# Scalar engine tables loaded by hand, and one more tile in the first of two finishing passes

**Profile.** One profiled execution on the slowest core, in us unless ns is written; L12 is line 12 of the kernel. 1 busy time (PEld: TensorE's weight loads), 2 busy tenths in 40 slices (PEclk: granted clock), 3 DMA queues, 4 the chain that ended last, 5 costly groups with the idle time before them and its releaser, 6 DMA issues.

```text
span 2161.9 us, 15704 instructions
## 1 busy us (share of the span) xinstructions
PE 1217.1 (56%) x4932; PEld 542.4 (25%) x4932; DVE 1261.7 (58%) x2795; ACT 373.4 (17%) x1034; POOL 1169.8 (54%) x1197
## 2 busy tenths in 40 slices
PE   5898778474883365844446575455577322223553
PEld 2544343243331233311122231122332000000110
DVE  3344430776478977876664687666578566664001
ACT  1221310011131111211121131112103100002211
POOL 3012110241456774577767457776745777777773
PEclk9798988785896577876667786666878655566787
DMA  9211274484998999999999999999999999999997
GB/s 338 97 59 40 78 264 146 146 316 148 346 376 336 409 409 409 386 374 409 410 372 410 411 394 375 410 409 362 409 411 379 373 410 409 409 410 409 411 409 281
DMA packets 204306, 722.04 MB, mean 334 GB/s; under 512 B 23248, under 2 KB 25536, under 8 KB 203072
## 3 DMA queue, kind: packets, MB, share of 16 engines
q0 software_dynamic: 171168, 624.01, 74.0%
q1 hardware_dynamic: 33056, 97.03, 12.2%
HBM read 704.71 MB, written 15.70 MB: 333 GB/s over the span
## 4 chain that ended last, share of the span: by engine, by line
PE 27%; DMA 25%; DVE 13%; POOL 13%; issue 6%; ACT 4%; DVEq 0%; POOLq 0%; ACTq 0%
DMA arena<-peer_expert_v,idx_v 16%; POOL arena L600 9%; DMA arena<-peer_expert_u,idx_all 7%; PE PD L1046 7%; DVE arena L1392 5%; POOL arena L594 5%; PE PA L1235 4%; PE PD L968 3%; PE PB L1260 3%; PE PB L1235 3%; DMA lev<-w_out 2%; PE PB L1123 1%; PE PA L1186 1%; PE PA L1046 1%; DVE w L1529 1%
## 5 line engine op out<-in xcount | busy, mean ns | idle before, releaser
L594 POOL DMA_INDIRECT arena<-peer_expert_u,idx_all x576 | 544.0, 945 | 451.9 <-DVE arena L1392 195.4
L1392 DVE SCALAR_TENSOR_TENSOR arena<-arena,PC 128x1024 f32<-128x1024 f32 x576 | 676.8, 1217 | 156.5 <-DMA arena<-peer_expert_u,idx_all 149.9
L600 POOL DMA_INDIRECT arena<-peer_expert_v,idx_v x576 | 569.0, 988 | 252.7 <-issue 143.6
L1046 PE MATMUL PD<-arena,diag_v 128*32 128x512 f32 x1792 | 367.8, 896 | 516.1 <-DMA arena<-peer_expert_v,idx_v 491.0
L1046 PEld LDWEIGHTS PD<-arena,diag_v 128*32 128x32 f32 x1792 | 81.3, 143 | 761.5 <-issue 761.4
L822 ACT ACTIVATE diag_v<-consts,gate_all 128x32 f32<-128x32 f32 x576 | 137.5, 309 | 573.2 <-PE PD L1046 447.7
L968 PE MATMUL PD<-arena 128*128 128x512 f32 x384 | 176.1, 614 | 0.0
L1046 PE MATMUL PA<-arena,diag_v 128*32 128x512 f32 x512 | 87.9, 821 | 79.3 <-DMA arena<-peer_expert_v,idx_v 79.3
L1235 PE MATMUL PB<-lev,rows_t 128*128 128x512 f32 x160 | 85.1, 691 | 20.2 <-DMA lev<-w_out 14.7
L968 PEld LDWEIGHTS PD<-arena 128*128 128x128 f32 x384 | 74.1, 198 | 86.7 <-issue 86.1
L1457 DVE TENSOR_TENSOR PA<-PA,consts 128x128 f32<-128x128 f32 (+4 forms) x56 | 14.0, 250 | 135.1 <-PE PA L1104 134.7
(11 more groups left out here) (271 smaller groups left out, 1514.2 us busy)
## 6 DMA issues: line engine op xcount, KB each, us to landing
lev<-w_out SPq DMA_DIRECT2D x40, 512.0 KB, 10.0
lev<-peer_w_query SPq DMA_DIRECT2D x40, 512.0 KB, 8.5
arena<-w_in SPq DMA_DIRECT2D x8, 2048.0 KB, 14.0
arena<-peer_expert_u,idx_all POOLq DMA_INDIRECT x576, 9.6
arena<-peer_expert_v,idx_v POOLq DMA_INDIRECT x576, 10.5
arena<-w_in POOLq DMA_DIRECT2D x4, 2048.0 KB, 8.9
act<-staged SPq DMA_DIRECT2D x4, 1796.0 KB, 9.0
staged<-arena POOLq DMA_DIRECT2D x5, 1024.0 KB, 5.6
```

The lines of the kernel that those rows point to most:

```text
L594: pool.indirect_dma_start(slot, None, peer_expert_u[0], bass.IndirectOffsetOnAxis(ap=idx_all[:, k:k + 1], axis=0)).then_inc(arrived, 16)
L600: pool.indirect_dma_start(slot, None, peer_expert_v[0], bass.IndirectOffsetOnAxis(ap=idx_v[:, k:k + 1], axis=0)).then_inc(arrived, 16)
L1046: ins = pe.matmul(psum[c * STRIP:(c + 1) * STRIP, half * 512:(half + 1) * 512], diag_v[:, at * STRIP:(at + 1) * STRIP], ring[slot_of[v_pla ...
L1392: eng.scalar_tensor_tensor(out=slot, in0=slot, scalar=1.0, in1=h2_dots[:, :], op0=ALU.mult, op1=ALU.mult, accum_out=out).then_inc(free, 1)
```

**Starting point.**

| What | Value |
|---|---|
| time, median of 3 | 2165.29 us |
| span of the profiled execution | 2161.9 us |
| PE busy | 1217.1 us (56%) |
| DVE busy | 1261.7 us (58%) |
| ACT busy | 373.4 us (17%) |
| POOL busy (mostly gather issue) | 1169.8 us (54%) |
| DMA moved | 722.04 MB, mean 334 GB/s |
| table loads on ACT | 45, of 1283 ns each |

**Task.**

```python
def rms_norm(x, gain):
    y = x32 * lax.rsqrt(jnp.mean(x32 * x32, axis=-1, keepdims=True) + EPS)
    return (y * gain).astype(x.dtype)

def trunk_layer(x, ...):
    h = rms_norm(x, norm1_gain)
    q, k, v, logf, hq, hk, hlogf, hi, hg = mixer_projections(h, w_in, ...)   # logf: log_sigmoid, hlogf: log
    att = fox_prompt(q, k, v, logf)            # or fox_sample: softmax with cumulated log f
    o, S = hgrn_prompt(hq, hk, hlogf, hi)      # exponentials of cumulated log f
    mix = concat([att, hgrn_output(o, hg, ...)])   # o * rsqrt(mean(o * o) + EPS) per head
    x = x + mix @ w_out
    h2 = rms_norm(x, norm2_gain)
    return x + peer_ffn(h2, ...)

def peer_ffn(x, w_query, sub_keys, expert_u, expert_v):    # 16 experts of 16384 for each of 8 heads
    gate = softmax(top_s)
    act = gelu(einsum('thkd,td->thk', expert_u[eidx], x))
    return einsum('thk,thkd->td', gate * act, expert_v[eidx])

y = rms_norm(x, final_norm_gain)
```

**Modification.** The table sets are named in the program: one set that holds logarithm and exponential is loaded at the start and used for every root; the other logarithms get the logarithm's own set, loaded ahead and followed by a load of the common one; gelu gets its set before the last norm's rows are turned (tiles 1 to 4) and after it the common one comes back. In the end, tile 3's residual, norm and store move from the second finishing pass to the first, behind a wait for tile 3's value sums.

```diff
+LOG_EXP, LOG, GELU = "natural_log_exp_and_others", "natural_log", "gelu_and_others"
...
+            def tables(name):
+                eng.preload_act_table_set(name)
+
+            tables(LOG_EXP)
...
             link(eng.activation(fg_e, fg_a, ACT.Exp, scale=-1.0))
+            tables(LOG)
             eng.activation(fg_l, fg_e, ACT.Ln, bias=1.0).then_inc(fg_ln, 1)
+            tables(LOG_EXP)
...
+            tables(LOG)
             eng.wait_ge(f_ready, 1)
             eng.activation(act[:, SHL:SHL + 512], w2[:, 512:1024], ACT.Ln).then_inc(staged_act, 1)
+            tables(LOG_EXP)
...
                         link(eng.activation(later_e, later_a, ACT.Exp, scale=-1.0))
+                        tables(LOG)
                         eng.activation(later_e, later_e, ACT.Ln, bias=1.0).then_inc(later_ln, 1)
+                        tables(LOG_EXP)
                     if group == G_HGATE and i == LATER - 1:
+                        tables(LOG)
                         eng.wait_ge(later_hf, 1)
                         eng.activation(buf_c, buf_c, ACT.Ln).then_inc(later_hf_ln, 1)
+                        tables(LOG_EXP)
...
                 inverse_root(1)
+                if t:
+                    tables(GELU)
                 diagonals(t, "rows")
...
                 if t:
                     gelu(t - 1)
+                    tables(LOG_EXP)
...
+            tables(GELU)
             diagonals(TILES, "end")
             gelu(TILES - 1)
+            tables(LOG_EXP)
             diagonals(TILES, "last")
-            inverse_root(PARTS)
+            inverse_root(PARTS + 1)
             diagonals(TILES, "rest")
-            inverse_root(2)
+            inverse_root(1)
...
-            finish(0, PARTS)
-            eng.wait_ge(y_ready, PARTS)
+            eng.wait_ge(v_free, values_before(TILES - 1))
+            finish(0, PARTS + 1)
+            eng.wait_ge(y_ready, PARTS + 1)
             eng.wait_ge(v_free, values_before(TILES))
-            finish(PARTS, TILES)
+            finish(PARTS + 1, TILES)
```

**Estimate beforehand.** The prediction took the gathers to fill the DMA engines from about 600 us on. It summed 2.6 (tile 0's roots) + 1.3 (tile 1's roots) + 3.8 (end) = 7.7 us less, so 2157.5 us, range 2151 to 2164.

**Outcome.** Run time went down by 0.70%.

The changed kernel took 2150.10 us (median of 5 runs, 2148.39 to 2152.31) against 2165.49 us before (median of 5): a ratio of 0.9930, 95% interval 0.9918 to 0.9942, so 15.4 us less, twice the 7.7 us that were forecast and under the range. Timed once more in a later set it had the ratio 0.9942 (0.9930 to 0.9955).

A forecast was written before the change was run, and what follows sets the result against it.

The forecast's parts named there:

- a removed load is worth nothing from about 600 us on: Tiles' later stretch: gathers fill the DMA engines (share 1.01 at 1640 to 1980 us), so removed table loads save 0.
- the half price of tile 1's loads: Tile 1's two roots: DMA engines only partly idle there, so the removed loads count half, 1.3 us.
- The end: Second finishing pass, one tile instead of two: 5.0 us less, 1.3 us back for a store, about 3.8 us gained.
- 1.3 us back for tile 3's store: Among the last gathers: tile 3's 0.5 MB store now falls there and costs 1.3 us at 399 GB/s.
- The feared stall: First pass's root for four tiles: late sums stall ring, TensorE and gathers some 10 us, 2170 us; slower by over 0.2%: 0.04.
- complete long before: Before the second pass: VectorE idles 127 us, so waiting for tile 3's sums should not hold ScalarE's diagonals.
- One load for each root, not two: Roots ahead of the saturated stretch: the logarithm's load hides in ScalarE's wait; only the exponential's 1.28 us counts.
- The first root is hidden: Start of the kernel: the very first root probably hides behind the load of the weights, no gain counted.
- tile 0's two roots: On the chain ahead of the gathers: one load saved per root, together 2.6 us, gathers start that much earlier.

**Why the prediction was right about the end and wrong about the middle.**

The kernel became 15.4 us faster (2165.5 to 2150.1 us; 12.3 us when timed again, 13.8 as the mean of the two ratios), and 7.7 us were forecast. The main cause of the gain is that table loads left the chain ScalarE to VectorE to TensorE in every tile, and that this chain still stops the gathers of expert rows at each tile's boundary: with only tile 3's finish moved, and every table load as before, the kernel took 3.7 us less, so the table loads are worth some 10 of the 13.8 us (known to 2 or 3). The second cause is that moved finish, which shortens the end. The step that failed is that a removed load is worth nothing from about 600 us on; with it go the half price of tile 1's loads and gelu's load, which had no term.

- **The end: right.** Forecast were 5.0 us less behind the last sum, with one tile's add, square and scaling and one table load gone, and 1.3 us back for tile 3's store. Measured were 5.1 us less from the last add to the end (13.4 to 8.3), and 1.0 us back (the last gather started 10.4 us earlier than in the kernel before, where those ahead of the store had started 11.4 us earlier). With the finish part alone the kernel took 3.7 us less. The feared stall did not occur. Tile 3's sums were not complete long before, as was argued: VectorE waited 7.2 us for them (to 1969.99 us). But it handed ScalarE the four tiles' sums at 1980.1 us, and ScalarE reached that root only at 2001.8 us.
- **One load for each root, not two: right.** The logarithm's load ran in ScalarE's wait; the exponential's 1.28 us lay between the two functions. With both loads put back in each of the four roots of tiles 0 and 1, the kernel took 5.2 us more (known to about 3 us); 4 x 1.28 is 5.1, and two loads each would be 10.3. The Trainium skill, "ScalarE: Activation LUTs", "Table sets: the hidden batching unit", names the set that has both functions; the trace agrees, with 0.24 us from the start of the logarithm to the start of the exponential where it was 1.5.
- **Tile 1's two roots count half: wrong.** With four extra loads in each root of tiles 0 and 1 the kernel took 19.3 us more of 20.5 put in, and of the 10.3 us put into tile 1's roots the gathers behind them show 10.3. They count in full, so the two single loads there are worth 2.6 us and not 1.3.
- **From about 600 us on a load is worth nothing, since the gathers fill the DMA engines: wrong.** With four extra loads in each root of tiles 2 to 4 the kernel took 17.1 us more, of 30.8. The forecast read saturation from one window of 340 us with a share of 1.01; the page's slices, of 54 us each, stand at 9 in most places from the eleventh on and hide the same holes. Windows of 5 us in the same trace show them (stretch, length, busy time of PE, PEld, DVE, ACT, POOL, granted clock, DMA share, GB/s), each beside a restart of GpSimd, whose idle time and who ended it stand in brackets:

```profile
905.00:910.00 5.00, 5.00 (x48) 1.39 (x40) 4.86 (x33) 2.20 (x10) 3.78 (x5) 0.96 0.75 240
1645.00:1650.00 5.00, 5.00 (x29) 1.30 (x25) 5.00 (x39) 1.16 (x5) 1.34 (x2) 0.55 0.69 274
```

```profile
904.56 0.94 POOL L600 DMA_INDIRECT arena<-peer_expert_v,idx_v  x1 [14.38 <-PE PD L1046]
1648.36 0.94 POOL L600 DMA_INDIRECT arena<-peer_expert_v,idx_v  x1 [14.73 <-PE PD L1046]
```

  At a tile's boundary all 17 buffers hold rows that wait: for the dot products that VectorE does behind the root, or for the value sums that TensorE does behind gelu and the diagonals. GpSimd then issues nothing for 8 to 19 us, the DMA engines work off what they have, and what is left of the pause is lost. The Trainium skill, "Perfetto Trace Analysis", "Optimization Strategy", says to find the gaps between slices on the limiting engine within the time of the regime, and that a recurring gap can mean too few buffers. The trace agrees: in the kernel before, the DMA share falls to 0.75 and 0.69 where GpSimd had stood for 14.4 and 14.7 us for want of a free buffer.
- **The chain that ended last was read for tile 0 alone.** The same chain of the kernel before holds 15 table loads, 19.2 us: the exponential's in both roots of all five tiles, gelu's in tiles 1 to 4, and the last root's. Two of them (start us, us, what), tile 2's first root and its gelu:

```profile
825.65 1.28 ACT L738
893.73 1.28 ACT L842
```

  In the changed kernel's two profiles it holds 3.8 and 4.2 us of loads. So some 15 us of loads left the chain, and 3.8 us of other work at the end, where 13.8 us were gained. A load on the chain is no free one, but in the late stretch it is worth a part of its length, as the 17.1 of 30.8 us say.
- **Gelu's load was not in the sum: an omission.** The forecast priced roots alone. Four extra loads ahead of each gelu cost 17.5 us of 20.5. In the real change gelu's load moved away, but one for the common set came right behind gelu, so on the path to the diagonals it is worth about 0.5 us a tile.
- **The first root is hidden: not contradicted, though a second root at the start was not looked at.** With both roots ahead of tile 0 given their two loads again the kernel had 0.9932 of the time before, the same as without them; 1.3 us would not have shown.

How the missing 6 us (7.7 us by the first timing) split between tile 1, the late roots and gelu is known only roughly. Single loads put back cost 5.2 us (roots of tiles 0 and 1), 1.7 (roots of tiles 2 to 4) and between 0 and 3.2 (gelu), each known to 2 or 3 us. Compared stretch by stretch in the profiles of all kernels that are the same there (one or two like the kernel before, five or six like the changed one), the time to the first gather gave 1.3 us more than forecast, tile 1 gave 1.5 more, tiles 2 to 4 gave 2.6 where nothing was forecast, and the end 0.9 more. The fourfold loads show that all three places lie on the path; they do not show what one load costs, as part of a short pause is absorbed.

**What to carry to other kernels.**

A long window with a full DMA share doesn't make the other engines free: look at windows of a few microseconds where the issuing engine pauses for want of a buffer, since there the compute chain sets the pace. Follow the chain that ended last over the whole span before pricing a removed wait: what stands on it late may count in part, and every kind of instruction on it is a candidate. When single effects are as small as the intervals, put in four times the suspected cost; its share tells whether the place is on the path, not what one unit is worth.

**What the runs showed of the hardware.**

- Six profiles of kernels that are the same up to the first gather (two of the changed kernel, four with extra loads placed later) started it at 406.24, 409.25, 413.44, 407.95, 409.56 and 408.09 us: a spread of 7 us ahead of all that was being measured. About 1 us of it goes with the granted TensorE clock. From 54 to 74 us the changed kernel's first profile had 0.89, and the run with two loads in each root of tiles 2 to 4 had 0.80, both means between the levels of 1.2 and 2.4 GHz; ahead of it TensorE waits for the later tiles' rows (15.1 us in the first profile). From the forget gates' exponential to the fourth projection's evacuation it took 9.64 and 10.59 us:

```profile
54.00:74.00 20.00, 19.19 (x59) 10.41 (x60) 15.36 (x16) 11.64 (x15) 0.00 (x0) 0.89 0.08 26
```

```profile
54.00:74.00 20.00, 17.52 (x47) 9.07 (x48) 16.08 (x16) 10.29 (x13) 0.00 (x0) 0.80 0.19 45
```

  The rest of the spread is not explained here: the changed kernel's second profile had 0.90 in the same 20 us and started the first gather 3.0 us later than its first. So of the 6.4 us by which the changed kernel's first profile led the kernel before at the first gather, only 2.6 are the loads' doing by the price of tile 0's two roots (2 x 1.28), and a lead at one place in one pair of profiles is no measure of a few microseconds.
- A switch of table sets cost its load and nothing else: 1.28 us, and the next function began within 0.02 us of its end (kernel before: load at 2153.91 us for 1.28, exponential at 2155.20). The Trainium skill, "ScalarE: Activation LUTs", "What ACT_TABLE_LOAD costs", gives 1283 ns for the load, which the trace shows, and some 1380 ns of draining beside it, which it doesn't; by the measurement 1.28 us is the whole.
